# Decoder block on eight cores: steps of attention ahead of the wait for the own bank, splits of x behind them, weighed x in pairs of column tiles

## The chip, the cores and the metric

The kernel is one program on eight cores of one Trainium2 chip. It computes a whole decoder block for 512 tokens of 2048 features. Cores 0 to 3 are one die, 4 to 7 the other. The metric is the device time of the slowest core, in microseconds.

## The reference, cut to what matters

```python
def reference(x, ...):
    h = x
    mix = hybrid_mixer(rms_norm(h, pre_mix_g), w_in, ...)
    h = h + rms_norm(mix, post_mix_g)
    ff = (silu(rms_norm(h, pre_ffn_g) @ w_gate) * (... @ w_up)) @ w_down
    return h + rms_norm(ff, post_ffn_g)

def hybrid_mixer(xn, ...):
    qa, fa, ia, ga, qb, kc, vc, ks, vs, kw, vw, nsa_g, merge_a, merge_b = split(xn @ w_in)
    oa = hgrn2_mixer(qa, fa, ia, ga)      # gated linear recurrence, 8 heads of 128
    ya = (norm(oa) * silu(ga)) @ w_proj_a
    ob = nsa_mixer(qb, kc, vc, ...)       # compressed, selected and window attention,
    yb = ob @ w_proj_b                    # 16 heads of 64, 4 heads of keys
    return (sigmoid(merge_a) * ya + sigmoid(merge_b) * yb) @ w_out
```

All is float32. With 512 tokens, the selected blocks and the window both come to causal attention over all tokens. The kernel writes the recurrence as weights over earlier tokens, `att` below, and so takes the input projection `ia` of a weighed x: it first weighs x by `att` (one tile of 128 features at a time), and then multiplies the weighed x by the columns of `w_in` for `ia`.

## The kernel before

**Who does what.** Each core finishes 64 tokens of its own. What all later tokens need (forget gates, keys, values, their compressed forms) it computes itself for all 512 tokens, so it needs nothing of the other cores. Each core streams all weights it needs through its own memory, 512 units of 512 KB; a step of the stream is written as block.unit, so mb2.0 is the first unit of block mb2. TensorE's program is one loop over the list STREAM; ScalarE's and VectorE's programs loop over the same list and do at each unit what their function `side` has for it. Nothing else sets the order: an engine runs its list in order, and semaphores tie the lists together.

**Two forms of matmul.** Units of the blocks C, F0, F1, K, V and of x itself (X0 to X7, from `x_tok`) are split: ScalarE rounds a unit to `w_hi` (`split_hi`, L1080) and VectorE takes the rest, `w_lo` (L1435), in rings of 3. TensorE then multiplies three times, hi by hi, hi by lo and lo by hi, each with 128 columns of weights and 512 moving columns. The blocks of the own tokens (qa, sg, ma, qb, mb, later pb, pa, o, g, u, d) are not split: `own_whole` multiplies a unit in full float32, two halves of 64 rows each for even and odd tiles of the contraction. A C, F0, F1, K or V unit is followed by as many own units as `ROUNDS` says, one number for each of its eight units.

**The own bank.** Blocks qa to mb3 all gather in bank 4 of PSUM, eight units to a block. When the last unit is done, ScalarE moves one half of the rows away (L1117) and VectorE joins the other to it (for mb: L1811, `merge_gates_first` for mb0 and mb1, `merge_gates_second` for mb2 and mb3). The first unit of the next block must not write the bank sooner, so TensorE waits on `own_taken` at unit 0 of each block (L990). It does that ahead of `own_whole`, which first calls `side` and then issues the unit's matmuls.

**Steps of attention.** 16 steps (8 pairs of heads, two each) stand in `side` at the units that `STEP_AT` names: mb1.5, 1.6, 1.7, all of mb2 and mb3, and two at X0. At step k TensorE turns the probabilities of step k-3 (L618), computes the values of step k-5 (out to `ob` by VectorE's copy, L1714), and then the score of step k (bank 6), which waits until ScalarE has read the score before it (`exp_done`). Behind a score, VectorE takes the maximum (`negmax`, L1550), ScalarE exponentiates (L1151), VectorE scales (`probs`, L1560).

**x weighed and projected.** `weigh_x(d)` makes the weighed tile d: 12 matmuls of `att_hi` or `att_lo` with the split of unit X(d/2). ScalarE takes it out (`take_weighed`, L1193). `project(u, d)` multiplies it by unit I d: 16 matmuls of 64 rows. For d below 12 a unit of pb follows each I unit. Today weigh_x(d+2) stands behind that pb unit, and for d of 12 and 13 behind the I unit; the splits of X units are issued ahead of `side` on both engines, ten units ahead of the unit itself or when the unit two splits earlier comes (`splits_at`).

**Slots.** SP's queue issues a load as soon as its slot is free. Slots come free by `unit_done` of the unit that held them before, or when a region of other data has been read for the last time (`RING_GROWS`, `PASSING`): at V7 the ring gets 16 places, at I15 (`Y_FREE`) the places 0, 4, 8 and 112 KB. Units follow each other in one ring of places, so one load that waits holds up all behind it.

Of the kernel before, what the change touches and what calls it, by code (L numbers as in the profile page):

```python
# [35 lines left out]
DT = D // P  # L36
# [96 lines left out]
def turn_places():  # L133
# [18 lines left out]
    [("mb1", 5), ("mb1", 6), ("mb1", 7)] + [(b, q) for b in AFTER_ROUNDS for q in range(8)] + [("X", 0), ("X", 0, 1)])}  # L152
# [28 lines left out]
    (Y_FREE, [0, 4, 8, 112]),  # L181
# [56 lines left out]
def hybrid_block(nc, w, x_t, x_tok, x_own, w_gate, vecs, consts, mask, rope_k, pe, w2, b2, g_post, g_postf, out):  # L238
    with ExitStack() as ctx:
# [323 lines left out]
        def _(pe_):  # L563
# [388 lines left out]
            def own_whole(u, name, q, tokens, bank, last_q):  # L952

                side(name, q, 0)
                pe_.wait_ge(landed[lands[u]], landed_at[u])
                for j in range(2):
                    done = mm(ps[OWN * j:OWN * (j + 1), bank, :], tokens[:, 2 * q + j, :],
                              raw[slot_of[u]][:, j * T:(j + 1) * T], q == 0, q == last_q)
                    done.then_inc((even_done, unit_done)[j], 1)
# [22 lines left out]
            for u, (name, q) in enumerate(STREAM):  # L982
                if name in ROUND_NAMES:
                    all_tokens(u, name, q)
                elif name in OWN_BLOCKS:
# [3 lines left out]
                    if q == 0:  # L989
                        pe_.wait_ge(own_taken, n - 1 if name in OWN_BANK else n)  # L990
                    if name[:2] == "pb":
                        if name == "pb0" and q == 0:
                            pe_.wait_ge(o_ready, PAIRS)
                        own_whole(u, name, q, OBF, OWN_BANK[name], 3)
                        d = 4 * FILLERS.index(name) + q
                        if d < 12:
                            weigh_x(d + 2)
                    else:
                        own_whole(u, name, q, XO, 4, 7)
                elif name == "X":  # L1000
                    if q == 0:
                        side(name, 0, 0)
                        weigh_x(0)
                        side(name, 0, 1)
                        weigh_x(1)
                elif name == "I":
                    side(name, q, 0)
                    project(u, q)
                    if q >= 12 and q + 2 < DT:
                        weigh_x(q + 2)  # L1010
# [55 lines left out]
        def _(act):  # L1066
# [166 lines left out]
            def side(name, q):  # L1233
# [91 lines left out]
                if here == ("X", 0):  # L1325
                    take_weighed(0)
                    take_weighed(1)
                if name == "I" and q + 2 < DT:
                    take_weighed(q + 2)
# [86 lines left out]
            for u, (name, q) in enumerate(STREAM):  # L1416
                for n in splits_at(u):
                    split_hi(n)
                side(name, q)
            norm_square(ps[0:OWN, 3, :], 2, 3, d_sq, d_summed)  # L1420
# [3 lines left out]
        def _(dve):  # L1424
# [408 lines left out]
            for u, (name, q) in enumerate(STREAM):  # L1833
                for n in splits_at(u):
                    split_lo(n)
                side(name, q)
            dve.wait_ge(d_sq, 4)
# [122 lines left out]
```

## Time and profile before

| what | value |
|---|---|
| median of 3 runs | 958.32 us (958.0 to 958.46) |
| the profiled execution itself | 957.79 us |
| its span, core 6, the slowest | 956.0 us |
| spans of the other cores | 950.1 to 954.5 us |
| busy share PE, PEld, DVE, ACT | 88%, 47%, 27%, 21% |
| moved by DMA | 277.33 MB, mean 290 GB/s |
| chain that ended last | PE 62%, DMA 33%, DVE 2%, ACT 2% |

PE is TensorE's matmuls, PEld its weight loads, DVE VectorE, ACT ScalarE, SP the engine that issues the loads. A row of the timeline gives start, duration of one (or of a run of like instructions, x4), engine, line, what it writes and reads, and in brackets the idle time ahead of it and who ended it. Matmuls overlap, so a duration is longer than the distance to the next start; where the text counts pace, it takes starts. PEclk is the granted clock of TensorE in parts of 2.4 GHz, DMA the busy share of the core's 16 DMA engines.

### The profile page before, as it was taken

How to read it: one execution, taken by the hardware profiler on the slowest of the kernel's cores; microseconds unless marked ns; L12 is line 12 of the kernel's file. 1: busy time of each engine (PE TensorE's matmuls, PEld its weight loads, DVE VectorE, ACT ScalarE, POOL GpSimd, SP SyncE). 2: the span in 40 equal slices, each digit the busy share in tenths (PEclk: the TensorE clock that was granted, in tenths of full speed). 3: DMA queues.
4: the chain of work that ended last, by engine and by line, in shares of the span. 5: the costliest groups of instructions: out<-in, count | busy, mean ns of one | idle time of the engine just before them, and what ended most of it. 6: DMA issues, size and time to landing. Idle time of an engine off the chain costs nothing.

```text
span 956.0 us, 11083 instructions; the slowest of 8 cores (950.1 to 956.0 us)
## 1 busy us (share of the span) xinstructions
PE 845.1 (88%) x4411; PEld 448.2 (47%) x4411; DVE 254.1 (27%) x434; ACT 204.1 (21%) x325; POOL 26.9 (3%) x26
## 2 busy tenths in 40 slices
PE   8999999999999998999998999999677667776765
PEld 7767786556665674556673344333222222211111
DVE  4666453224444453451213111000000000000001
ACT  4624342112222132453321222010000001000000
POOL 4401000000000000000000000000000000000000
PEclk8999999999999999999999998999999999999998
DMA  8947657888876558987998999999999999999996
GB/s 263 328 146 243 198 199 219 246 287 282 291 238 220 185 190 256 342 285 268 329 332 294 328 347 346 321 341 344 332 336 350 326 341 344 332 340 337 339 337 220
DMA packets 60834, 277.33 MB, mean 290 GB/s; under 512 B 7056, under 2 KB 7216, under 8 KB 45616
## 3 DMA queue, kind: packets, MB, share of 16 engines
q1 hardware_dynamic: 60176, 274.52, 85.6%
q0 software_dynamic: 608, 2.11, 0.9%
q8 instruction: 35, 0.57, 0.3%
q14 instruction: 15, 0.12, 0.1%
HBM read 275.03 MB, written 0.52 MB: 288 GB/s over the span
## 4 chain that ended last, share of the span: by engine, by line
PE 62%; DMA 33%; DVE 2%; ACT 2%; issue 1%; DVEq 0%; SPq 0%; ACTq 0%
PE ps L565 60%; DMA w_raw<-in_w 33%; ACT w_hi L1080 1%; PE ps L618 1%; DVE w_lo L1435 1%; DVEq L1430 0%; DVE y L1845 0%; DVE own_out L1799 0%; ACT own_out L1350 0%; ACT own_out L1117 0%; DVE negmax L1550 0%; ACT probs L1151 0%; DVE merge_gates_first L1801 0%; ACT junk L1226 0%; PE ps L797 0%
## 5 line engine op out<-in xcount | busy, mean ns | idle before, releaser
L565 PE MATMUL ps<-w_raw,h_gained 128*64 128x512 f32 x704 | 169.6, 616 | 41.9 <-DMA w_raw<-in_w 41.8
L565 PE MATMUL ps<-w_raw,hidden 128*64 128x512 f32 x352 | 92.7, 645 | 39.1 <-DMA w_raw<-in_w 38.9
L565 PEld LDWEIGHTS ps<-w_raw,h_gained 128*64 128x64 f32 x704 | 46.5, 139 | 146.5 <-issue 80.7
L1435 DVE TENSOR_TENSOR w_lo<-w_raw,w_hi 128x1024 fp32r<-128x1024 f32 x56 | 73.4, 1310 | 155.2 <-ACT w_hi L1080 154.7
L565 PE MATMUL ps<-x_hi,w_hi 128*128 128x512 f32 x256 | 103.7, 411 | 6.0 <-ACT w_hi L1080 3.2
L565 PE MATMUL ps<-w_raw,own_x 128*64 128x512 f32 x448 | 106.5, 609 | 0.0
L565 PE MATMUL ps<-x_lo,w_hi 128*128 128x512 f32 x256 | 99.7, 395 | 0.0
L565 PE MATMUL ps<-x_hi,w_lo 128*128 128x512 f32 x256 | 98.7, 390 | 0.0
L1080 ACT ACTIVATE w_hi<-w_raw 128x1024 fp32r<-128x1024 f32 x56 | 59.2, 1057 | 158.9 <-DMA w_raw<-in_w 123.0
L565 PEld LDWEIGHTS ps<-w_raw,hidden 128*64 128x64 f32 x352 | 23.9, 143 | 105.4 <-DMA w_raw<-in_w 72.6
L565 PEld LDWEIGHTS ps<-x_hi,w_hi 128*128 128x128 f32 x256 | 49.0, 192 | 28.1 <-DVE w_lo L1435 8.1
L1782 DVE TENSOR_SCALAR up_out<-ps,rstd_h 128x512 f32<-128x512 f32 x11 | 8.3, 751 | 194.8 <-PE ps L565 194.8
L565 PEld LDWEIGHTS ps<-w_raw,own_x 128*64 128x64 f32 x448 | 28.7, 137 | 52.7 <-issue 52.7
L565 PEld LDWEIGHTS ps<-x_lo,w_hi 128*128 128x128 f32 x256 | 49.0, 191 | 9.5
L565 PEld LDWEIGHTS ps<-x_hi,w_lo 128*128 128x128 f32 x256 | 48.0, 188 | 10.3
L1389 ACT ACTIVATE own_out<-ps,rstd_h 128x512 f32<-128x512 f32 x11 | 7.6, 687 | 166.2 <-PE ps L565 166.2
L565 PE MATMUL ps<-w_raw,merged 128*64 128x512 f32 x128 | 31.3, 597 | 0.0
L1823 DVE TENSOR_TENSOR y<-ps,g_postf 64x512 f32<-64x512 f32 x4 | 2.7, 682 | 103.0 <-ACT junk L1226 103.0
L1407 ACT ACTIVATE own_out<-ps 128x512 f32<-128x512 f32 x4 | 2.4, 597 | 126.0 <-PE ps L565 126.0
L565 PE MATMUL ps<-w_hi,x_hi 128*128 128x512 f32 x64 | 26.9, 421 | 2.3 <-DVE w_lo L1435 2.3
L565 PE MATMUL ps<-att_hi,w_hi 128*128 128x512 f32 x64 | 26.9, 420 | 0.0
L565 PE MATMUL ps<-att_lo,w_hi 128*128 128x512 f32 x64 | 25.2, 393 | 0.0
(290 smaller groups left out, 856.3 us busy)
## 6 DMA issues: line engine op xcount, KB each, us to landing
w_raw<-in_w SPq DMA_DIRECT2D x268, 512.0 KB, 9.6
w_raw<-in_w SPq DMA_DIRECT2D x118, 1024.0 KB, 27.3
x_in<-in_x_t SPq DMA_DIRECT2D x8, 512.0 KB, 13.0
w_raw<-in_x_tok SPq DMA_DIRECT2D x8, 512.0 KB, 11.6
cmp_in_k<-cmp_in_k POOLq DMA_DIRECT2D x2, 256.0 KB, 5.1
cmp_in_v<-cmp_in_v POOLq DMA_DIRECT2D x2, 256.0 KB, 6.5
rope_k<-in_rope_k POOLq DMA_DIRECT2D x1, 512.0 KB, 7.2
x_own<-in_x_own POOLq DMA_DIRECT2D x1, 512.0 KB, 5.7
```

Source lines behind the costliest of these rows:

```text
L565: return nc.tensor.matmul(o, l, r, start=start, stop=stop, skip_group_check=True)
L618: o = nc.tensor.transpose(ps[:, 5, c * P:(c + 1) * P], PB[k % 3][:, c * P:(c + 1) * P], ident)
L1080: act_fn(whi[n % SPLIT_RING][:], raw[r], ACT.Copy).then_inc(hi_ready, 1)
L1389: act_fn(og[j % 2][:], ps[:, 4 * (j % 2), :], ACT.Identity, scale=rh[:]).then_inc(gate_out, 1)
L1407: act_fn(ob[j % 2][:], ps[:, j % 2, :], ACT.Copy).then_inc(d_out, 1)
L1435: tt(low[r], raw[r], whi[p][:].bitcast(F32), SUB).then_inc(lo_ready, 1)
L1782: ts(ou[j % 2][:], ps[:, 4 * (j % 2) + 1, :], rh[:], None, MUL).then_inc(up_out, 1)
L1823: tt(Y[:, j * T:(j + 1) * T], ps[0:OWN, 2 + j % 2, :], GPF[:, j * T:(j + 1) * T], MUL).then_inc(d_gained, 1)
```

## The change

1. `ROUNDS`: the own units of qa0 stand behind C3 (two), C5 (two), C6 (two) and C7 (two), where they stood behind C2 to C5 (one each), C6 and C7 (two each).
2. `STEP_AT`: the first step stands at mb1.4 instead of mb1.5; the second and third stay.
3. `own_whole` takes the number for `own_taken` and waits for it behind `side` and ahead of the unit's matmuls.
4. ScalarE and VectorE issue the split of an X unit behind `side` of the unit at which it is due; the other splits stay ahead.
5. At X(q) both its tiles are weighed one after the other, and the two I units with their pb units follow. ScalarE takes both tiles at X(q).
6. The places 0, 4 and 8 KB come free at X7 instead of I15.

```diff
--- before.py
+++ after.py
@@ -60,7 +60,7 @@
 
 
 ROUNDS = (
-    ("C", ("qa0",), (0, 0, 1, 1, 1, 1, 2, 2)),
+    ("C", ("qa0",), (0, 0, 0, 2, 0, 2, 2, 2)),
     ("F0", ("qa1", "w1k", "w1v"), (0, 4, 0, 4, 0, 4, 0, 4)),
     ("F1", ("sg0", "sg1", "ma0", "ma1"), (0, 8, 0, 8, 0, 8, 0, 8)),
     ("K", ("qb0", "qb1", "ma2", "ma3"), (0, 8, 0, 8, 0, 8, 0, 8)),
@@ -149,7 +149,7 @@
 STEPS = 2 * PAIRS
 
 STEP_AT = {place: n for n, place in enumerate(
-    [("mb1", 5), ("mb1", 6), ("mb1", 7)] + [(b, q) for b in AFTER_ROUNDS for q in range(8)] + [("X", 0), ("X", 0, 1)])}
+    [("mb1", 4), ("mb1", 6), ("mb1", 7)] + [(b, q) for b in AFTER_ROUNDS for q in range(8)] + [("X", 0), ("X", 0, 1)])}
 
 PARTS = ["cmp0", "cmp1", "q"]
 
@@ -178,7 +178,8 @@
     (LAST_KEYS_FREE, [Z_AT + 44]),
     (QUERIES_FREE, [Z_AT + 48, 121, Z_AT + 68]),
     (HEADS_FREE, [Z_AT + 72]),
-    (Y_FREE, [0, 4, 8, 112]),
+    (("X", 7), [0, 4, 8]),
+    (Y_FREE, [112]),
 )
 
 PASSING = (
@@ -949,9 +950,11 @@
                             done.then_inc(bank_done, 1)
                 done.then_inc(unit_done, 1)
 
-            def own_whole(u, name, q, tokens, bank, last_q):
+            def own_whole(u, name, q, tokens, bank, last_q, taken=0):
 
                 side(name, q, 0)
+                if taken:
+                    pe_.wait_ge(own_taken, taken)
                 pe_.wait_ge(landed[lands[u]], landed_at[u])
                 for j in range(2):
                     done = mm(ps[OWN * j:OWN * (j + 1), bank, :], tokens[:, 2 * q + j, :],
@@ -986,28 +989,20 @@
                     n = OWN_BLOCKS.index(name)
                     if name == "qa0":
                         pe_.wait_ge(xo_ready, q + 1)
-                    if q == 0:
-                        pe_.wait_ge(own_taken, n - 1 if name in OWN_BANK else n)
                     if name[:2] == "pb":
                         if name == "pb0" and q == 0:
                             pe_.wait_ge(o_ready, PAIRS)
-                        own_whole(u, name, q, OBF, OWN_BANK[name], 3)
-                        d = 4 * FILLERS.index(name) + q
-                        if d < 12:
-                            weigh_x(d + 2)
+                        own_whole(u, name, q, OBF, OWN_BANK[name], 3, 0 if q else n - 1)
                     else:
-                        own_whole(u, name, q, XO, 4, 7)
+                        own_whole(u, name, q, XO, 4, 7, 0 if q else n)
                 elif name == "X":
-                    if q == 0:
-                        side(name, 0, 0)
-                        weigh_x(0)
-                        side(name, 0, 1)
-                        weigh_x(1)
+                    side(name, q, 0)
+                    weigh_x(2 * q)
+                    side(name, q, 1)
+                    weigh_x(2 * q + 1)
                 elif name == "I":
                     side(name, q, 0)
                     project(u, q)
-                    if q >= 12 and q + 2 < DT:
-                        weigh_x(q + 2)
                 elif name in ("w1k", "w1v"):
                     hidden_cmp(u, ("w1k", "w1v").index(name), q)
                 elif name in LATE:
@@ -1322,11 +1317,9 @@
                         round_keys(int(what[1]))
                 if here in PARTS_AT:
                     round_att(PARTS_AT.index(here))
-                if here == ("X", 0):
-                    take_weighed(0)
-                    take_weighed(1)
-                if name == "I" and q + 2 < DT:
-                    take_weighed(q + 2)
+                if name == "X":
+                    take_weighed(2 * q)
+                    take_weighed(2 * q + 1)
                 if here == SIGMOID_AT:
 
                     act.wait_ge(own_taken, OWN_BLOCKS.index("mb3") + 1)
@@ -1414,9 +1407,13 @@
             round_x(1)
             split_hi(1)
             for u, (name, q) in enumerate(STREAM):
-                for n in splits_at(u):
+                ahead = [n for n in splits_at(u) if STREAM[SPLIT_UNITS[n]][0] != "X"]
+                for n in ahead:
                     split_hi(n)
                 side(name, q)
+                for n in splits_at(u):
+                    if n not in ahead:
+                        split_hi(n)
             norm_square(ps[0:OWN, 3, :], 2, 3, d_sq, d_summed)
             norm_root(2)
 
@@ -1831,9 +1828,13 @@
             rest_x(1)
             split_lo(1)
             for u, (name, q) in enumerate(STREAM):
-                for n in splits_at(u):
+                ahead = [n for n in splits_at(u) if STREAM[SPLIT_UNITS[n]][0] != "X"]
+                for n in ahead:
                     split_lo(n)
                 side(name, q)
+                for n in splits_at(u):
+                    if n not in ahead:
+                        split_lo(n)
             dve.wait_ge(d_sq, 4)
             nc.vector.tensor_reduce(tot[:, 2:3], ssq[:, 2, :], AX.X, ADD).then_inc(tot_ready, 1)
             gain_down(3)
```

TensorE at the end of mb1 and the start of mb2, before; `own_x` is the own tokens' x, `probs` the probabilities, `mask_bf` begins a score, `keys_..` are the keys' halves.

```order
L565 MATMUL ps<-w_raw_49,own_x 64x512 [waits unit_landed8]
L565 MATMUL ps<-w_raw_49,own_x 64x512
L618 MATMUL ps<-consts,probs_167 128x128 [waits p_ready,turn_taken,own_taken]
L618 MATMUL ps<-consts,probs_167 128x128 x3
L565 MATMUL ps<-mask_bf,ident_bf 128x512 [waits exp_done,keys_parts_ready,parts_lo_ready]
L565 MATMUL ps<-keys_lo_over_hi_162,q_hi_first 128x512
L565 MATMUL ps<-keys_lo_over_hi_162,q_lo 128x512
L565 MATMUL ps<-w_raw_49,own_x 64x512 [waits unit_landed0]
L565 MATMUL ps<-w_raw_49,own_x 64x512
```

The same place, after.

```order
L566 MATMUL ps<-w_raw_49,own_x 64x512 [waits unit_landed8]
L566 MATMUL ps<-w_raw_49,own_x 64x512
L619 MATMUL ps<-consts,probs_167 128x128 [waits p_ready,turn_taken]
L619 MATMUL ps<-consts,probs_167 128x128 x3
L566 MATMUL ps<-mask_bf,ident_bf 128x512 [waits exp_done,keys_parts_ready,parts_lo_ready]
L566 MATMUL ps<-keys_lo_over_hi_162,q_hi_first 128x512
L566 MATMUL ps<-keys_lo_over_hi_162,q_lo 128x512
L566 MATMUL ps<-w_raw_49,own_x 64x512 [waits unit_landed0,own_taken]
L566 MATMUL ps<-w_raw_49,own_x 64x512
```

The wait for `own_taken` has moved from the turn of the probabilities, over the score, to the first matmul of mb2.0.

VectorE at mb2.6 and mb2.7, before; `w_lo` is the rest of X0, `negmax` begins the work on a score, `ob` is the copy of the values, `merge_gates_second` the join at the end of mb2.

```order
L1560 TENSOR_SCALAR probs_168<-probs_168,rsum 128x512
L1435 TENSOR_TENSOR w_lo_50<-w_raw_49,w_hi_67 128x1024 [waits hi_ready]
L1550 TENSOR_REDUCE negmax<-ps 128x1 [waits s_done]
L1556 RECIPROCAL rsum<-expsum 128x1 [waits exp_done]
L1558 TENSOR_TENSOR rsum<-rsum,gates 128x1
L1560 TENSOR_SCALAR probs_169<-probs_169,rsum 128x512
L1714 COPY ob<-ps 128x64 [waits v_done,v_done_first]
L1550 TENSOR_REDUCE negmax<-ps 128x1 [waits s_done]
```

The same place, after.

```order
L1557 TENSOR_SCALAR probs_168<-probs_168,rsum 128x512
L1547 TENSOR_REDUCE negmax<-ps 128x1 [waits s_done]
L1553 RECIPROCAL rsum<-expsum 128x1 [waits exp_done]
L1555 TENSOR_TENSOR rsum<-rsum,gates 128x1
L1557 TENSOR_SCALAR probs_169<-probs_169,rsum 128x512
L1432 TENSOR_TENSOR w_lo_50<-w_raw_49,w_hi_67 128x1024 [waits hi_ready]
L1711 COPY ob<-ps 128x64 [waits v_done,v_done_first]
L1547 TENSOR_REDUCE negmax<-ps 128x1 [waits s_done]
```

`w_lo` has moved from ahead of mb2.6's maximum to behind its `probs`, ahead of mb2.7's copy of `ob`.

TensorE in the middle of X, before: `weighed_x` is an I unit, `ob` a pb unit, `att_..` the weighing of the next tile (12 in a row).

```order
L565 MATMUL ps<-att_hi,w_lo_50 128x512
L565 MATMUL ps<-w_raw_49,weighed_x_74 64x128 [waits weighed_x_ready,unit_landed24]
L565 MATMUL ps<-w_raw_49,weighed_x_74 64x128 x7
L565 MATMUL ps<-w_raw_49,ob 64x512 [waits unit_landed4]
L565 MATMUL ps<-w_raw_49,ob 64x512
L565 MATMUL ps<-att_hi,w_hi_68 128x512 [waits weighed_x_ready,lo_ready]
L565 MATMUL ps<-att_lo,w_hi_68 128x512
```

The same block, after.

```order
L566 MATMUL ps<-att_hi,w_lo_50 128x512
L566 MATMUL ps<-w_raw_49,weighed_x_73 64x128 [waits weighed_x_ready,rdiag_ready]
L566 MATMUL ps<-w_raw_49,weighed_x_73 64x128 x7
L566 MATMUL ps<-w_raw_49,ob 64x512 [waits unit_landed23,own_taken,o_ready]
L566 MATMUL ps<-w_raw_49,ob 64x512
L566 MATMUL ps<-w_raw_49,weighed_x_74 64x128 [waits weighed_x_ready,unit_landed24]
L566 MATMUL ps<-w_raw_49,weighed_x_74 64x128 x7
L566 MATMUL ps<-w_raw_49,ob 64x512 [waits unit_landed4]
L566 MATMUL ps<-w_raw_49,ob 64x512
L566 MATMUL ps<-att_hi,w_hi_68 128x512 [waits weighed_x_ready,lo_ready]
L566 MATMUL ps<-att_lo,w_hi_68 128x512
```

Two I units and two pb units stand in a row between runs of 24 weighing matmuls, where one of each stood between runs of 12.

## Rows read from the trace of the kernel before

**Rows 1.** Chain of waits, slowest core (6): start us, us, what

```profile
572.74 84.99 PE ps L565 x401
657.73 28.12 DMA w_raw<-in_w
```

**Rows 2.** Windows, core 6: us, five engines busy (x), PEclk, DMA share, GB/s

```profile
376.00:382.00 6.00, 5.83 (x20) 2.66 (x22) 1.84 (x6) 1.97 (x4) 0.00 (x0) 0.72 1.01 300
...
400.00:410.00 10.00, 8.07 (x60) 4.09 (x59) 3.83 (x10) 3.44 (x8) 0.00 (x0) 0.83 1.01 381
410.00:500.00 90.00, 89.22 (x663) 58.66 (x663) 24.14 (x42) 34.24 (x51) 0.00 (x0) 1.00 0.88 304
500.00:530.00 30.00, 25.38 (x142) 11.85 (x140) 9.02 (x17) 4.49 (x14) 1.03 (x2) 0.94 0.84 282
530.00:940.00 410.00, 327.76 (x1430) 111.45 (x1431) 24.48 (x45) 32.80 (x68) 0.49 (x1) 0.97 1.00 339
```

**Rows 3.** Windows, core 4, the same columns

```profile
410.00:500.00 90.00, 89.23 (x661) 59.69 (x658) 20.83 (x34) 33.10 (x54) 0.00 (x0) 1.00 0.91 306
500.00:530.00 30.00, 24.84 (x126) 10.28 (x124) 11.23 (x21) 3.50 (x8) 1.03 (x2) 1.00 1.00 314
```

**Rows 4.** Timeline, TensorE, C: start us, us, engine line op out<-in [idle before]

```profile
31.17 0.39 PE L565 MATMUL ps<-x_hi,w_lo 128*128 128x512 f32 x1
...
35.96 0.39 PE L565 MATMUL ps<-x_hi,w_lo 128*128 128x512 f32 x1
...
37.29 0.50 PE L565 MATMUL ps<-x_hi,w_hi 128*128 128x512 f32 x1
```

**Rows 5.** Timeline, TensorE, four own units in a row

```profile
329.47 3.65 PE L565 MATMUL ps<-w_raw,own_x 128*64 128x512 f32 x16
```

**Rows 6.** Timeline, TensorE, mb1.4 and the second score

```profile
362.74 1.08 PE L565 MATMUL ps<-w_raw,own_x 128*64 128x512 f32 x4
...
366.49 0.38 PE L565 MATMUL ps<-mask_bf,ident_bf 128*128 128x512 bf16 x1 [0.68 <-ACT probs L1151]
```

**Rows 7.** Timeline, TensorE, mb2.0 and mb2.1

```profile
376.17 0.66 PE L618 MATMUL ps<-consts,probs 128*128 128x128 f32 x4 [1.93 <-DVE merge_gates_first L1811]
...
377.63 1.75 PE L565 MATMUL ps<-w_raw,own_x 128*64 128x512 f32 x4
...
381.67 1.08 PE L565 MATMUL ps<-w_raw,own_x 128*64 128x512 f32 x4
```

**Rows 8.** Timeline, TensorE, mb2.6, mb2.7, mb3.0 and mb3.1

```profile
397.53 1.08 PE L565 MATMUL ps<-w_raw,own_x 128*64 128x512 f32 x4
...
400.54 1.08 PE L565 MATMUL ps<-w_raw,own_x 128*64 128x512 f32 x4
403.55 0.33 PE L565 MATMUL ps<-probs_cmp_t,v_cmp 32*64 32x64 f32 x4 [1.93 <-DVE merge_gates_second L1811]
...
406.33 1.98 PE L565 MATMUL ps<-w_raw,own_x 128*64 128x512 f32 x4
...
410.36 1.08 PE L565 MATMUL ps<-w_raw,own_x 128*64 128x512 f32 x4
```

**Rows 9.** Timeline, the split of X0 (VectorE), a wait in mb3 (TensorE)

```profile
396.79 1.22 DVE L1435 TENSOR_TENSOR w_lo<-w_raw,w_hi 128x1024 fp32r<-128x1024 f32 x1 [0.92 <-ACT w_hi L1080]
...
418.38 0.33 PE L565 MATMUL ps<-probs_cmp_t,v_cmp 32*64 32x64 f32 x4 [0.67 <-DVE ob L1714]
```

**Rows 10.** Timeline, TensorE, one round of X

```profile
437.83 0.50 PE L565 MATMUL ps<-att_hi,w_hi 128*128 128x512 f32 x1
...
440.79 1.09 PE L565 MATMUL ps<-w_raw,weighed_x 128*64 128x128 f32 x16
441.71 1.03 PE L565 MATMUL ps<-w_raw,ob 128*64 128x512 f32 x4
442.67 0.50 PE L565 MATMUL ps<-att_hi,w_hi 128*128 128x512 f32 x1
```

**Rows 11.** Timeline, ScalarE, an eviction of weighed x

```profile
436.05 0.69 ACT L1193 ACTIVATE weighed_x<-ps,vecs 128x512 f32<-128x512 f32 x1 [2.89 <-PE ps L565]
```

## The prediction

> **What bounds the kernel now.** I read the chain of waits first, because busy shares say nothing about which engine sets the end. Its long pieces up to 657.7 us are TensorE's (the longest, 85.0 us, from 572.74 on), and from 657.73 on they are loads of `w_raw` [rows 1]. The reader is to see a hand-over: up to somewhere past 500 us TensorE sets the pace, behind it the stream of weights does.
>
> The second view is the busy time by stretch, for the DMA column [rows 2]. From 530 to 940 us the DMA engines are busy all the time (1.00, 339 GB/s). The bytes of a run are fixed, so from there the end moves only as the stream's start moves. Before that the stream has holes: 12% of the 90 us from 410 on (10.8 us) and 16% of the 30 us from 500 on (4.8 us). A load waits there for a slot that TensorE has not yet emptied. Work of TensorE that is done sooner before some 525 us closes or shifts such holes, and each closed microsecond is one off the end. On core 4 the stretch from 500 on has no hole, but 9% of 410 to 500 (8.1 us) is open [rows 3], so that core has something to win back too. The clock column has the third fact: 0.72 at 376 to 382 us and 0.83 at 400 to 410 us on core 6, and 1.00 over 410 to 500.
>
> The rest is the timeline of TensorE where the change touches it. Each term below is time on TensorE before that, and I count it one to one at the end.
>
> **The change, part by part.**
>
> *Units of qa0 in pairs.* Four lone qa0 units between tiles of C become two pairs: two round trips between the two forms of matmul go. In a C tile matmuls start 0.228 us apart (31.17 to 35.96 is 21 of them). From the last of the tile to the first of the next, over one own unit, it is 1.33 us [rows 4]. An own unit among its like takes 0.86 us, (3.65 - 1.08) / 3 [rows 5]. So 1.33 - 0.23 - 0.86 = 0.25 us belong to the switch, and the first matmul behind it takes 0.50 instead of 0.39 us: 0.35 us together. Two of them: **0.7 us** (0.4 if the longer first matmul is no loss of its own). The load order changes with it: C3's weights come two loads sooner, F0's first come behind C5, some 4 us later, but are not read before the tile C7 is done. I cost that at nothing. If it were late, the first tile of F0 would wait for it.
>
> *A rule that speaks against this term.* The rows show that a switch costs 0.25 to 0.35 us [rows 4, 5]. The Trainium skill ("TensorE: Matmul & The Clock Gate", Part 2, step 1) says that TensorE pulls weight loads ahead of matmuls in flight, "So *next* tile's weights load while *this* tile's matmul runs". By that alone a switch would be free, and this term and the one on the pairs of X would be zero. The trace doesn't agree for a switch of form.
>
> *First step at mb1.4.* From mb1.4's own unit (362.74) to the second score (366.49) it is 3.75 us, of which 0.68 us is a wait for the first step's exponentials [rows 6]. Now the first score stands ahead of that unit and a whole further unit (mb1.5) lies between the scores: the wait goes and one switch with it, 0.68 + 0.25 = **0.9 us** (0.7 to 1.0). mb2's and mb3's steps stay where they were.
>
> *Step's work ahead of the wait for the own bank.* At mb2.0 TensorE idles 1.93 us until VectorE has joined mb1's halves. Only then come the turn of the probabilities and the score, 1.46 us up to the own unit at 377.63 [rows 7]. Those 1.46 us now fit in the 1.93 us, and only the own unit waits: it starts at 376.17. **1.5 us.** What is late next is the score's own wait for the last exponentials, some 0.2 us, which is inside this gap. Then comes the clock. Behind the idle the own unit takes 1.75 instead of 1.08 us and the step 4.04 us (377.63 to 381.67); the granted clock of that stretch is 0.72, so part of it ran at 1.2 instead of 2.4 GHz. At full clock this step without values takes 0.96 (an own unit, as in [rows 10]) + 1.46 (turn and score) + a wait of 0.2, 2.6 us by estimate: **1.4 us** more, and 0 if the clock falls anyway.
>
> At mb3.0 the pattern returns: idle 1.93 us up to 403.55, own unit at 406.33 and the next at 410.36, 4.03 us later, where a full-clock step takes 3.01 us (397.53 to 400.54) [rows 8]. Without the wait the own unit would come 3.33 us (such a step plus the 0.3 us of compressed values) behind 400.54, at 403.9. But the split of X0 now stands behind mb2.6's step on ScalarE and VectorE. Its `w_lo` (1.22 us) used to run in VectorE's slack ahead of the maximum [rows 9]. Now it waits for a `w_hi` that itself waits for mb2.6's exponentials, and mb2.7's copy of `ob`, maximum and join queue behind it. I estimate the join 1.0 us later than today, the own unit at 404.5: **1.8 us** (2.5 if nothing is pushed, 0.6 if the push is twice as long). The clock gives **1.0 us** more (4.03 - 3.01), or 0.
>
> *Split of X1 behind mb3.3.* Its `w_lo` today makes TensorE wait 0.67 us for `ob` [rows 9]. Moved, it pushes the maximum of mb3.4 instead, and by mb3.6 TensorE waits for the same copy again. **0.2 us** (0 to 0.7).
>
> *X and I in pairs.* Today one round takes 4.84 us (437.83 to 442.67): 2.96 us from the first weighing matmul to the projection, 0.92 us, then the pb unit with 0.96 us [rows 10]. Twelve matmuls at 0.23 us would be 2.76 us, and a pb unit among its like 0.86 us: 0.20 + 0.10 = 0.3 us for each return trip. 15 runs of weighing matmuls become 8, 7 trips less: **2.0 us** (1.4 to 2.5). What covers the evictions: that of the even tile runs beside the weighing of the odd one (2.76 us), that of the odd one beside a projection and a pb unit (1.8 us); after d = 12 only beside one projection (0.92 us), which today's eviction of 0.69 us [rows 11] just fits. ScalarE's two sigmoids of the gates with their table loads stand between two evictions today, in one of these rounds, and no round waits for them; between the first pair and the second they have the longer stretch of a pair. If the cover went, the price would be the excess, seven times.
>
> *Places 0, 4 and 8 KB freed at X7 instead of I15.* The stream gets three slots about 3 us sooner near 500 us, where it then meets the wait for pa2's unit all the same. Nothing.
>
> **Sum.** Core 6: 0.7 + 0.9 + 1.5 + 1.4 + 1.8 + 1.0 + 0.2 + 2.0 = 9.5 us. The clock term at mb2.0 is core 6's bad luck; a core without it gains 8.1 us. The time is that of the slowest of eight, so I take the middle, 8.8 us. The profiled execution took 957.8 us (span 956.0), so 949.0; the median of the runs shown is 0.5 us above it: **949.5 us**.
>
> **The rivals.**
> 1. *The stream doesn't follow.* TensorE is 8 to 9 us sooner, but holes of the stream between 410 and 500 us close only by half. For: core 4 has no hole after 500, so it can win only from those. Against: they are waits for slots, which come sooner. Gain: the first two terms (1.6 us, ahead of 410 us), plus half of the 8.1 us of holes: 5.7 us, 952.6 us.
> 2. *The waits come back.* The late splits push the joins so far that mb3.0 yields 0.6 us and the clock falls as before: 0.7 + 0.9 + 1.5 + 0 + 0.6 + 0 + 0 + 2.0 = 5.7 us, also 952.6 us. For: the joins are still waited for, by the own unit instead of the turn. Against: the 0.67 us wait at 418.38 [rows 9] lies in a stretch at full clock [rows 2], so short waits need not cost it.
> 3. *A switch is free* (the skill's rule above, here as: matmuls of either form follow each other at their own pitch): gain 8.8 - 0.7 - 2.0 - 0.3 = 5.8 us, 952.5 us. Against: [rows 4, 10].
> 4. *Slower: the pairs starve.* In each pair TensorE waits for the eviction of the odd tile, and the clock falls behind each wait as at mb2.0. Price: 0.7 us of wait and 1.4 us of low clock, seven times, 14.7 us against the 6.8 us won elsewhere: 957.8 + 7.9 + 0.5 = 966 us. It decides from 1.0 us a pair. Against: the cover above.
> 5. *The change does more than I count:* every bound at its good end, 0.7 + 1.0 + 1.5 + 1.4 + 2.5 + 1.0 + 0.7 + 2.5 = 11.3 us, 947 us.
>
> **Chances.** Forecast 0.55, rival 1 0.13, rival 2 0.14, rival 3 0.04, rival 4 0.04, rival 5 0.06, and 0.04 that nothing of it reaches the end (a change within 0.2%, 1.9 us, which is about what a measurement can tell from none). Faster: 0.92. Same: 0.04. Slower: 0.04. The range is 947.0 us (rival 5) to 953.5 us (the lower sum of rivals 1 to 3, and some 0.9 us for the slowest core).
>
> **What would show it.** In the profile afterwards: TensorE's waits for the joins of `merge_gates` below 0.6 us; no stretch below 0.9 clock at 374 to 382 and 400 to 410 us; rounds of X of 9.4 us for two tiles (today 9.7); the turn of `merge_gates_first` ahead of pa2 8 to 9 us sooner than today; a DMA share of 0.95 or more over 410 to 500. Wrong would be: TensorE sooner by 8 us at that turn and the end by less than 5 (rival 1), waits on `ob` or `probs` in place of the joins (rival 2), or a wait on `weighed_x` (rival 4).

## The result

The changed kernel takes 0.9904 of the time before (95% interval 0.9878 to 0.993); the median of its comparable runs is 948.1 us, against 949.5 us forecast. In two later sets of runs, each beside the kernel before, the same kernel came to 0.9896 (0.9873 to 0.9919) and 0.989 (0.9842 to 0.9937). In some executions of either kernel the cores of a die have a low clock and the time is some per cent longer; these are left out of all times and ratios here.

The profiled execution took 953.75 us. The mean granted clock of TensorE was 0.943 to 0.951 on cores 0 to 5 and 0.976 on cores 6 and 7, so the rows below are of core 6 (span 939.2 us, 956.0 before). The page of the slowest core, and the windows of core 6 over the places of [rows 2] (the own units at mb2.0 and mb3.0 lie 12 and 16 us sooner there; 9.9 us of that lie ahead of V, where this core had been late before, so the spans of single cores aren't compared):

```profile
span 951.8 us, 11083 instructions; the slowest of 8 cores (937.5 to 951.8 us)
PE 71%; DMA 25%; DVE 2%; ACT 1%; issue 0%; DVEq 0%; SPq 0%; ACTq 0%
```

```profile
355.00:370.00 15.00, 14.69 (x174) 8.09 (x171) 6.42 (x17) 5.24 (x13) 0.00 (x0) 1.00 1.01 372
370.00:376.00 6.00, 6.00 (x58) 3.25 (x56) 3.04 (x9) 2.75 (x6) 0.00 (x0) 1.00 0.96 330
390.00:400.00 10.00, 9.77 (x88) 5.38 (x89) 6.75 (x18) 5.62 (x12) 0.00 (x0) 1.00 1.02 336
410.00:500.00 90.00, 86.39 (x592) 58.49 (x592) 17.87 (x26) 27.14 (x43) 0.00 (x0) 0.98 0.98 326
500.00:530.00 30.00, 28.44 (x112) 9.20 (x113) 5.78 (x10) 4.74 (x8) 1.53 (x3) 0.89 0.94 311
530.00:940.00 410.00, 320.54 (x1396) 108.14 (x1391) 25.84 (x48) 30.85 (x66) 0.00 (x0) 0.96 0.97 328
```

Two columns are to be read. The clock is 1.00 where it was 0.72 and 0.83. And the DMA share from 410 to 500 us rose from 0.88 to 0.98, from 304 to 326 GB/s: the holes of [rows 2] are closed there but for 2% (on the other seven cores the share is 1.00, where it was 0.87 to 0.91). From 500 to 530 us it rose from 0.84 to 0.94. The 0.97 of the last row is no new hole: the kernel ends at 939.2 us, and up to 923 us the share is 1.00 as before. The page's chain has more PE and less DMA than before (62% and 33%) because it is that of a core with a low clock; in a second execution of the same kernel without that it is PE 60%, DMA 34%.

TensorE's timeline of core 6 at the places of [rows 4], [rows 6, 7], [rows 8], [rows 9] and [rows 10]:

```profile
43.83 0.39 PE L566 MATMUL ps<-x_hi,w_lo 128*128 128x512 f32 x1
44.15 1.94 PE L566 MATMUL ps<-w_raw,own_x 128*64 128x512 f32 x8
46.01 0.50 PE L566 MATMUL ps<-x_hi,w_hi 128*128 128x512 f32 x1
...
365.29 1.08 PE L566 MATMUL ps<-w_raw,own_x 128*64 128x512 f32 x4 [0.22 <-DVE merge_gates_first L1808]
...
386.68 1.08 PE L566 MATMUL ps<-w_raw,own_x 128*64 128x512 f32 x4
...
390.51 1.08 PE L566 MATMUL ps<-w_raw,own_x 128*64 128x512 f32 x4 [0.23 <-DVE merge_gates_second L1808]
...
393.44 1.08 PE L566 MATMUL ps<-w_raw,own_x 128*64 128x512 f32 x4
...
399.70 1.08 PE L566 MATMUL ps<-w_raw,own_x 128*64 128x512 f32 x4
...
406.57 0.33 PE L566 MATMUL ps<-probs_cmp_t,v_cmp 32*64 32x64 f32 x4 [0.39 <-DVE ob L1711]
...
408.04 1.08 PE L566 MATMUL ps<-w_raw,own_x 128*64 128x512 f32 x4
...
422.13 0.50 PE L566 MATMUL ps<-att_hi,w_hi 128*128 128x512 f32 x1
...
427.84 1.09 PE L566 MATMUL ps<-w_raw,weighed_x 128*64 128x128 f32 x16
428.76 1.03 PE L566 MATMUL ps<-w_raw,ob 128*64 128x512 f32 x4
429.62 1.04 PE L566 MATMUL ps<-w_raw,weighed_x 128*64 128x128 f32 x16
430.49 1.03 PE L566 MATMUL ps<-w_raw,ob 128*64 128x512 f32 x4
431.45 0.50 PE L566 MATMUL ps<-att_hi,w_hi 128*128 128x512 f32 x1
```

The two waits of 1.93 us for a join are 0.22 and 0.23 us now, at the own unit instead of the turn and the values. The wait for `ob` is 0.39 us (0.67 before), the wait for the first step's exponentials is gone. The own units at 386.68, 390.51, 393.44, 399.70 and 408.04 us are mb2.7, mb3.0, mb3.1, mb3.3 and mb3.6. Two tiles of x take 9.32 us (422.13 to 431.45), against twice 4.84.

The same count over all eight cores, as medians of the distance between the starts of two instructions, is what the experiments are read by. From V on it differs by some 0.1 us between runs of one kernel. Ahead of 290 us it differs by several us from core to core in every kernel (loads come late), so of C only the single rows are used.

| TensorE, us | before | changed | forecast |
|---|---|---|---|
| first V tile to the recurrence's past (mb1.7) | 70.8 | 69.8 | 0.9 less |
| from there to mb2's first turn | 7.8 | 5.8 | 1.5 less |
| from there to the first compressed values | 5.8 | 5.6 | 0 to 1.4 less |
| from there to the first weighing matmul | 46.7 | 43.1 | 3.0 less |
| from there to the last unit of I | 72.7 | 70.1 | 2.0 less |

With the 0.7 us of C that is 10.1 us. Before, the third stretch was 5.2 us on four cores, 6.5 us on three (core 6 among them, at the low clock) and 8.0 us on one; now it is 5.6 us on all. So the four cores that had kept their clock behind mb2.0 take 0.4 us more in this stretch, and the other four 0.9 to 2.4 us less. Medians of stretches don't add up to the median of the whole: core by core, the change from the first V tile to the last unit of I is 8.7 to 8.8 us on three cores and 10.0 to 10.3 us on five, core 6 among them, 0.7 us of C not counted.

### The profile page after: what moved, and what is told of

The parts are those of the page before. It is cut to its first block, busy times and chain, and to the rows that moved or that the text cites. A ratio compares the mean times of both kernels' runs of the same rounds, so it can differ in the third digit from the quotient of the medians.

```text
span 951.8 us, 11083 instructions; the slowest of 8 cores (937.5 to 951.8 us)
## 1 busy us (share of the span) xinstructions
PE 866.8 (91%) x4411; PEld 456.8 (48%) x4411; DVE 256.5 (27%) x434; ACT 203.9 (21%) x325; POOL 26.7 (3%) x26
## 4 chain that ended last, share of the span: by engine, by line
PE 71%; DMA 25%; DVE 2%; ACT 1%; issue 0%; DVEq 0%; SPq 0%; ACTq 0%
PE ps L566 70%; DMA w_raw<-in_w 25%; PE ps L619 1%; ACT w_hi L1075 0%; DVE w_lo L1432 0%; DVEq L1427 0%; ACT probs L1146 0%; DVE y L1846 0%; DVE own_out L1796 0%; ACT own_out L1343 0%; ACT own_out L1112 0%; DVE merge_gates_first L1798 0%; DVE negmax L1547 0%; ACT junk L1221 0%; ACT att_hi L1174 0%
## 5 line engine op out<-in xcount | busy, mean ns | idle before, releaser
L566 PE MATMUL ps<-w_raw,h_gained 128*64 128x512 f32 x704 | 180.1, 656 | 26.3 <-DMA w_raw<-in_w 26.3
L566 PEld LDWEIGHTS ps<-w_raw,h_gained 128*64 128x64 f32 x704 | 50.2, 147 | 137.2 <-issue 91.3
L566 PE MATMUL ps<-w_raw,own_x 128*64 128x512 f32 x448 | 104.3, 600 | 0.4 <-DVE merge_gates_second L1808 0.2
L566 PEld LDWEIGHTS ps<-w_raw,hidden 128*64 128x64 f32 x352 | 24.1, 145 | 106.1 <-DMA w_raw<-in_w 70.1
L566 PE MATMUL ps<-w_raw,merged 128*64 128x512 f32 x128 | 41.5, 761 | 0.0
## 6 DMA issues: line engine op xcount, KB each, us to landing
w_raw<-in_w SPq DMA_DIRECT2D x268, 512.0 KB, 10.3
```

The lines of the kernel that those rows point to most:

```text
L566: return nc.tensor.matmul(o, l, r, start=start, stop=stop, skip_group_check=True)
```

## The experiments

Below, the end is given twice: as the ratio of the times, which are those of the slowest core, and as the median span of the undisturbed cores (all core records of the timed runs with a mean clock of 0.965 or more), less the same for the kernel before in the same set of runs. There were three sets: all_again to single, slow_x to oa_ahead, and the rest. The second figure scatters less: for the changed kernel it was -10.2 and -9.6 us in two sets. But c_two_runs and places_late, whose TensorE takes the same time as the changed kernel's from V to I15, came to -12.0 and -8.6 us, so a difference of 1 us within a set, or of 2 us between sets, shows nothing.

**The changed kernel again.**

> The changed kernel once more, as the measure for the others. Both theories: 948 us, TensorE at the last unit of I at about 484 us (495.9 us before; medians of the eight cores).

Ratio 0.9896. TensorE's stretches are those of the table; undisturbed cores 944.1 us against 954.3, -10.2 us. Time (951.1 us) and last unit of I (486.5 us) came 2.5 to 3 us later than expected; the kernel before was also slower in this set, 961.1 us.

**The wait ahead of the step's work again.**

```diff
             def own_whole(u, name, q, tokens, bank, last_q, taken=0):
-                side(name, q, 0)
                 if taken:
                     pe_.wait_ge(own_taken, taken)
+                side(name, q, 0)
```

> The changed kernel with one part undone: TensorE waits for the own bank ahead of the step's work again. Theory (idle of TensorE ahead of 500 us counts one to one): the 1.9 us waits for the joins at mb2.0 and mb3.0 come back, with the low clock behind them on some cores; TensorE reaches the last unit of I 4 to 5.5 us later (488 to 490 us) and the end comes at 952 to 954 us. Rival (the wait had only been moved, the own unit waits for the same join): under 1.5 us later, end within 1.5 us of the changed kernel.

Ratio 0.9954 (0.9937 to 0.9971), undisturbed cores -2.3 us: of 10.2 us this part holds 7.9 (5.0 us by the times of the slowest core, 956.1 against 951.1). TensorE's stretches from the past on: 7.8, 6.5 and 48.2 us, 8.1 us more than in the changed kernel. So the theory holds, and the rival falls; but I had said 4 to 5.5 us on TensorE, and an end by 954 us. VectorE and TensorE of core 6 at mb3.0, and the window over it:

```profile
390.64 1.23 DVE L1432 TENSOR_TENSOR w_lo<-w_raw,w_hi 128x1024 fp32r<-128x1024 f32 x1 [0.92 <-ACT w_hi L1075]
391.79 0.22 DVE L1711 COPY ob<-ps 128x64 f32<-128x64 f32 x1
...
394.06 0.69 DVE L1808 TENSOR_TENSOR merge_gates_second<-ps,own_out 64x512 f32<-64x512 f32 x1 [0.59 <-ACT own_out L1112]
390.98 1.08 PE L566 MATMUL ps<-w_raw,own_x 128*64 128x512 f32 x4
394.81 0.48 PE L566 MATMUL ps<-probs_cmp_t,v_cmp 32*64 32x64 f32 x4 [2.75 <-DVE merge_gates_second L1808]
...
398.89 1.98 PE L566 MATMUL ps<-w_raw,own_x 128*64 128x512 f32 x4
390.00:402.00 12.00, 9.25 (x60) 5.08 (x59) 5.09 (x12) 3.84 (x8) 0.00 (x0) 0.72 0.95 321
```

The wait is 2.75 us, not 1.93, on all eight cores: the late split pushes the join by 0.8 us, where the prediction had 1.0. And on core 6 the clock falls to 0.72 over the stretch of the wait and what follows it. In the changed kernel the same late split is there, and the own unit waits 0.23 us, because turn, values and score (388 to 390.5 us) now stand in front of it.

**The splits ahead of the steps again.**

```diff
-                ahead = [n for n in splits_at(u) if STREAM[SPLIT_UNITS[n]][0] != "X"]
+                ahead = splits_at(u)
```

The same line is changed for ScalarE and for VectorE.

> The changed kernel with one part undone: the splits of X0 and X1 stand ahead of the steps again. My theory of the prediction: at mb3.0 this gives back some 0.7 us (the join of mb2 is not pushed), in mb3 the wait for the copy of ob (0.67 us) returns; together TensorE at X0 within 0.5 us of the changed kernel, end within 1 us. Rival (the late splits are what made mb3 quick, since its part gained 3.6 us where I had 3.0): TensorE at X0 1 to 2 us later, end 1 to 2 us later.

TensorE reaches the weighing 0.1 us later, undisturbed cores -10.6 us; no ratio, as only one of its six runs is comparable (949.6 us). VectorE's split of X0, then TensorE's own units mb2.7, mb3.0, mb3.3 and mb3.6 and its wait in mb3 (core 6):

```profile
385.14 1.23 DVE L1432 TENSOR_TENSOR w_lo<-w_raw,w_hi 128x1024 fp32r<-128x1024 f32 x1 [0.92 <-ACT w_hi L1075]
388.90 1.08 PE L566 MATMUL ps<-w_raw,own_x 128*64 128x512 f32 x4
...
392.24 1.08 PE L566 MATMUL ps<-w_raw,own_x 128*64 128x512 f32 x4
...
401.44 1.08 PE L566 MATMUL ps<-w_raw,own_x 128*64 128x512 f32 x4
403.18 0.33 PE L566 MATMUL ps<-probs_cmp_t,v_cmp 32*64 32x64 f32 x4 [0.67 <-DVE ob L1711]
...
410.27 1.08 PE L566 MATMUL ps<-w_raw,own_x 128*64 128x512 f32 x4
```

Two halves cancel. From mb2.7 to mb3.0 it is 3.34 us here and 3.83 us in the changed kernel, where the late split of X0 pushes the join: 0.49 us lost by it. From mb3.3 to mb3.6 it is 8.83 us here, with the 0.67 us wait for `ob` back, and 8.34 us in the changed kernel: 0.49 us won by the late split of X1. So the part is worth nothing together with the wait behind the step, and cost 1.5 us with the wait ahead of it (48.2 against the 46.7 of the kernel before, which has early splits).

**One tile of x at a time again.** `weigh_x(d + 2)` behind the pb unit, and `take_weighed` at the I units, as before.

> The changed kernel with one part undone: weighed x and its projections one tile at a time. Theory (a round trip between the two forms of matmul costs 0.3 to 0.4 us, and a microsecond of TensorE ahead of 500 us is one at the end): the stretch from the first weighing matmul to the last unit of I takes 72.8 us instead of 70.1, the end comes 2.7 us later, at 950.7 us. Rival 1 (the stream of weights doesn't follow): the stretch is longer by the same 2.7 us, the end by less than 1. Rival 2 (the gain in X came from the clock or the slots): the stretch stays within 1 us.

The stretch takes 72.7 us again, 2.6 more; one round is 4.84 us. Undisturbed cores -8.4 us, 1.9 us behind the changed kernel; there is no ratio, as too few of its runs are comparable. Rival 2 falls. Rival 1 had the end less than 1 us later; 1.9 us is nearer to the 2.7 of the theory, but with a scatter of some 1 us this doesn't settle it.

**TensorE later by 8.3 us, and sooner by 14.7 us.**

```diff
-                for c in range(NT):
+                for c in [c for _ in range(4 if d == 0 else 1) for c in range(NT)]:
```

> The changed kernel, with the 12 matmuls that weigh the first tile of x issued four times over: 36 more at 0.23 us, 8.3 us more on TensorE at 414 to 430 us, ahead of which nothing changes. Theory (the end has two bounds that lie close together, TensorE up to some 500 us and a stream of weights that runs without a hole from 360 us on; the part undone in wait_first cost TensorE 8.1 us and the end 5.5): the last unit of I 8.3 us later, holes in the DMA share of 410 to 500 us again (0.91 to 0.93), the end 5 to 6.5 us later than all_again. Rival 1 (one to one): the end 8.3 us later. Rival 2 (the stream alone counts): under 2 us.

```diff
                     mm(o, hi_x[:, s], AH[:, c, :], c == 0, False)
-                    mm(o, hi_x[:, s], AL[:, c, :], False, False)
```

> The changed kernel without the matmuls of att_lo with w_hi when x is weighed (so the weights of the recurrence lose their low part): 64 matmuls of 0.23 us less, 14.7 us less on TensorE between 414 and 484 us. Theory (the stream has no hole left from 360 us on, so TensorE's time there no longer sets the end): TensorE waits for loads in X or behind it, and the end comes at most 2 us sooner than all_again. Rival (one to one, as the prediction counted): 14 us sooner, 934 to 937 us.

Windows of core 6, first of the slower, then of the quicker kernel:

```profile
410.00:500.00 90.00, 87.77 (x616) 63.06 (x612) 16.17 (x24) 26.63 (x43) 0.00 (x0) 1.00 0.92 305
500.00:530.00 30.00, 27.07 (x122) 10.19 (x123) 7.91 (x14) 2.96 (x5) 1.03 (x2) 0.94 0.96 289
```

```profile
410.00:500.00 90.00, 85.50 (x637) 53.17 (x639) 25.53 (x42) 31.78 (x53) 1.03 (x2) 0.98 1.00 334
```

The slower kernel: TensorE 8.2 us later, the holes are back (0.92), ratio 1.0007 (0.9973 to 1.0041), undisturbed cores -2.0 us, 8 us less than the changed kernel won in its set: one to one, and my 5 to 6.5 was too little. The quicker: TensorE 14.6 us sooner, the stream full, undisturbed cores -11.9 us. That is 1.7 us beyond the changed kernel, whose figure is of another set, and nothing beyond c_two_runs (-12.0, below), which is of the same set and has all these matmuls.

By the slowest core it looks otherwise. The ratio is 0.9814 (0.974 to 0.9887), the three comparable times are 944.0 to 945.0 us, against 951.1 for the changed kernel in its set and 951.8 for c_two_runs; my theory allowed 2 us. The cores' records say where this comes from: in the comparable runs of this set, cores with a mean clock of 0.93 to 0.96 have a median span of 938.0 us in the quicker kernel (4 records), 947.1 us in c_two_runs (8) and 957.1 us in the kernel before (23). So on cores at a low clock TensorE's time still seems to count where the others have reached the floor. With four records and no experiment on it, that is not shown.

**Two runs of qa0 instead of four.**

```diff
-    ("C", ("qa0",), (0, 0, 0, 2, 0, 2, 2, 2)),
+    ("C", ("qa0",), (0, 0, 0, 0, 0, 0, 6, 2)),
```

> The changed kernel with the eight units of qa0 behind C6 (six) and C7 (two), two runs in place of four. Theory (0.4 us for a round trip between the two forms of matmul): the end of C and all of TensorE up to 500 us 0.8 us sooner than all_again; as the stream's slots there come with TensorE, all of it reaches the end, 0.8 us or 0.08%, hardly more than this can measure. Rival (part of the 0.8 us that the change won in C was the load order): no change at the end of C, or later, because C5 to C7 now wait for loads.

Nothing was won on TensorE behind C, and two switches saved in C meet a new wait there. Core 3, the end of C, TensorE and then ScalarE:

```profile
55.20 0.36 PE L566 MATMUL ps<-ones,square_sum_own 128*128 128x1 f32 x2
...
61.31 1.16 PE L566 MATMUL ps<-rstd_diagonal,ones 128*128 128x128 f32 x8 [1.80 <-DVE rstd_diagonal L1610]
57.88 1.06 ACT L1075 ACTIVATE w_hi<-w_raw 128x1024 fp32r<-128x1024 f32 x1 [10.93 <-DMA w_raw<-in_w]
58.85 0.25 ACT L1243 ACTIVATE std<-ps,eps 128x5 f32<-128x5 f32 x1
```

The sums of squares are done at 55.6 us. But ScalarE's root of them (L1243) stands behind the split of F0's first unit, whose load now comes behind six units of qa0 and is waited for until 57.88. So `rstd_diagonal` is late, and TensorE waits for it, 0.20 to 1.80 us on seven of the eight cores; from the sums of squares to the matmuls with it there are 5.1 us as a median, and 4.2 us on every core of the changed kernel. The rival is nearer: it is the load order, at the end of C rather than at C5 to C7. Ratio 0.9883 (0.9816 to 0.995), undisturbed cores -12.0 us.

**oa ahead of the join of pb3.** VectorE's two operations on oa at pb3.3 instead of pa0.0.

```diff
-                if here == ("pa0", 0):
+                if here == ("pb3", 3):
                     dve.wait_ge(ot_turned, 1)
```

> The changed kernel with VectorE's two operations on oa ahead of the join of pb3's halves, behind which they stood: TensorE's wait of 3.11 us for oa ahead of pa0 becomes 1.7 us. Theory (the stream without a hole sets the end): TensorE at pa0 1.4 us sooner, the end within 0.7 us of all_again. Rival (one to one): the end 1.4 us sooner.

> oa_ahead once more, directly beside the changed kernel. There TensorE came 3.1 us sooner behind pa3 (1.55 us less of waiting, and the units behind the wait no longer at the low clock), and the undisturbed cores ended 2.2 us sooner, measured against the kernel before of each call. Theory (half or more of TensorE's gain still reaches the end, since the holes that are left lie at 500 to 530 us, where this wait is): 1.5 to 3 us below all_third. Rival (without a hole in the stream nothing is left to gain, as for fast_x, where 14.6 us of TensorE gave 1.7): within 1 us of all_third.

> The changed kernel once more, beside the next three on the same chip. TensorE's stretches as in all_again: 43.1 us from the first compressed values to the weighing, 70.1 us from there to the last unit of I. Its time 1.0% below the kernel before.

Core 1 of all_again (the changed kernel), then core 1 of oa_again; the last row of each is the window 485 to 505 us:

```profile
493.38 7.07 PE L566 MATMUL ps<-w_raw,oa 128*64 128x512 f32 x24 [3.10 <-DVE oa L1744]
500.95 1.10 PE L566 MATMUL ps<-consts,merge_gates_first 128*128 128x64 f32 x8 [0.50 <-DVE merge_gates_first L1798]
485.00:505.00 20.00, 16.39 (x88) 6.69 (x86) 6.24 (x13) 3.23 (x13) 0.49 (x1) 0.91 0.96 330
```

```profile
493.72 5.37 PE L566 MATMUL ps<-w_raw,oa 128*64 128x512 f32 x24 [1.55 <-DVE oa L1744]
499.60 1.10 PE L566 MATMUL ps<-consts,merge_gates_first 128*128 128x64 f32 x8 [0.50 <-DVE merge_gates_first L1798]
485.00:505.00 20.00, 17.44 (x108) 7.90 (x106) 7.23 (x14) 3.92 (x13) 1.03 (x2) 1.00 1.00 323
```

The wait halves. From its end to the turn of `merge_gates_first` the same six units take 5.9 instead of 7.6 us, at a clock of 1.00 instead of 0.91 in the window: 3.2 us of TensorE for two moved operations. Not every core wins that much: behind 3.10 us of idle, 18 of 24 cores of the changed kernel's three traces took 1.3 to 2.8 us longer over these units, six took 5.9 us; behind 1.55 us all 16 cores took 5.9. As medians oa_again is 2.2 us quicker than all_third here.

The end: ratios 0.9858 (0.9794 to 0.9922) for oa_ahead and 0.9863 (0.982 to 0.9906) for oa_again. Undisturbed cores of oa_ahead -12.4 us, beside -12.0 for c_two_runs in its set; of oa_again -10.9 us, beside -9.6 for the changed kernel. The 1.2 us of the second lie between the two theories and within the scatter, so neither falls. It is the version with the lowest ratio of those that compute everything, 0.3% to 0.4% below the changed kernel, and by that not shown to be faster.

**The late wait alone, on the kernel before.** Only part 3 of the change.

> The kernel before with one part done alone: the wait for the own bank behind the step's work. Nothing else is changed, so the splits of x stand ahead of the steps and x is weighed tile by tile. Theory (idle time of TensorE counts one to one as long as the stream has holes, and the place of the splits doesn't matter once the wait is behind the step): 2.0 to 2.3 us less up to the first compressed values and 3.6 us less from there to the weighing (46.7 to 43.1 us), the end 5.5 to 6 us sooner than the kernel before. Rival (the part needs the late splits): under 2.5 us less in the second stretch, end 4 us sooner or less.

Core 6, the own unit at mb2.0 and the window:

```profile
374.68 1.08 PE L565 MATMUL ps<-w_raw,own_x 128*64 128x512 f32 x4 [0.22 <-DVE merge_gates_first L1811]
410.00:500.00 90.00, 89.46 (x659) 59.74 (x659) 20.05 (x37) 31.73 (x52) 0.00 (x0) 1.00 0.98 327
```

TensorE: 5.8, 5.6 and 43.2 us, 5.8 us less than before, of which 3.5 in the last stretch; the rival falls. Ratio 0.992 (0.9887 to 0.9953), undisturbed cores -5.1 us, where 5.5 to 6 were expected. This one part closes the holes between 410 and 500 us all but 2% on core 6, and all but 3% on any core.

**The three places at I15 again.** `(Y_FREE, [0, 4, 8, 112])`, part 6 undone.

> The changed kernel with one part undone: the places 0, 4 and 8 KB come free at I15 again instead of X7. Theory (the three slots come some 3 us sooner and the stream meets another wait for TensorE there all the same): the same time within 1 us, the same DMA share over 500 to 530 us. Rival (the part is worth what its three loads of 1.5 us would fill): 2 to 4 us slower than all_third, with a hole between 485 and 500 us.

Ratio 0.9893 (0.9843 to 0.9943) beside 0.989; undisturbed cores -8.6 beside -9.6 us; the DMA share of 485 to 500 us is 1.00 on core 4. The difference of 1 us is within the scatter: the part gives nothing that can be measured.

## Where the end follows TensorE, and where it stops

TensorE's stretches ahead of the last unit of I, the undisturbed cores' ends, both less the kernel before, and the ratio of the times of the slowest core:

| kernel | TensorE, us | end, us | ratio |
|---|---|---|---|
| slow_x | -1.9 | -2.0 | 1.0007 |
| wait_first | -2.0 | -2.3 | 0.9954 |
| late_wait_only | -5.8 | -5.1 | 0.992 |
| single | -7.5 | -8.4 | none |
| changed | -10.1 | -10.2, -9.6 | 0.9896, 0.989 |
| places_late | -10.1 | -8.6 | 0.9893 |
| c_two_runs (C not counted again) | -10.1 | -12.0 | 0.9883 |
| oa_again (3.0 of it behind I15) | -13.1 | -10.9 | 0.9863 |
| fast_x | -24.7 | -11.9 | 0.9814 |

On the undisturbed cores it is one to one up to 10 us, within a scatter of 1 to 2 us, and then a floor near 11 to 12 us. The DMA share of 410 to 500 us on core 6 goes with it: 0.88 before, 0.92 in slow_x and in wait_first, 0.98 in late_wait_only and the changed kernel, 1.00 in fast_x. The prediction read 8.1 to 10.8 us of holes there and up to 4.8 us behind 500; the floor lies within their sums, and the change takes nearly all of it. For the slowest core, by which the kernel is measured, the ratio of fast_x doesn't show such a floor.

## Why the prediction held, step by step

- **Bound and stream.** Right: the end moved with TensorE as long as there were holes. Rival 1 (the stream doesn't follow) falls for this change, and is what happens on undisturbed cores from there on.
- **qa0 in pairs, 0.7 us.** Right to the rows: over two own units it is 2.18 us from the last matmul of a tile to the next (43.83 to 46.01), where twice [rows 4] is 2.66. Less one pace of 0.23 that is 0.25, and 0.1 for the first matmul. What C as a whole won can't be read, as its loads come at other times on each core.
- **First step at mb1.4, 0.9 us.** 1.0 us.
- **mb2.0, 1.5 us and the clock.** Right in both cases that the sum kept apart: on core 6 2.0 us up to the turn and 0.9 behind it, together the 2.9 us forecast with the clock; on the four cores that had kept their clock 2.0 less 0.4, 1.6 us for the 1.5 forecast. With the wait gone no core shows the low clock there; with the wait put back six do (the third stretch of wait_first is 6.5 to 8.0 us on them, 5.2 us on two).
- **mb3.0 and X1, 3.0 us.** Each term was sized a little too small, 3.6 us in all. On core 6: mb3.0's own unit 1.96 us (5.79 from mb2.7 before, 3.83 now; 1.8 forecast), the clock behind it 1.1 us (4.03 and 2.93; 1.0 forecast), X1's split 0.5 us (8.83 and 8.34 from mb3.3 to mb3.6; 0.2 forecast). The push of the join by the late split was on the path, as priced: 3.83 us against 3.34 with early splits, 0.5 us for the 0.6 to 0.7 of the prediction. Missed was that the parts aren't additive: the late splits cost 1.5 us without the late wait, and with it X1's gain cancels X0's loss.
- **X in pairs, 2.0 us.** The largest miss of a term: 2.6 us, 0.37 a return trip where 0.3 was priced. The weighing gives the 0.21 us forecast (5.71 us for 24 matmuls, 2 times 2.96 before), but the four units behind it take 3.61 instead of 3.76 us: the second I unit and the first pb unit save as well (0.87 and 0.86 us), so 0.15 and not 0.10. The Trainium skill's rule ("TensorE: Matmul & The Clock Gate", Part 2, step 1), by which the weights of what comes next load under the running matmul, would have made the pairs worth nothing; single and the rows above show 0.37 us, and the measurement decides. What in the switch costs it wasn't tried.
- **Places.** Nothing, as forecast.
- **The sum.** 10.1 us measured on TensorE, 8.8 forecast. Most of the difference is in X in pairs (0.6) and in mb3.0 with X1 (0.6). On core 6 it is 10.9 us for 9.5, on the three cores with the least loss before 9.4 to 9.5 for 8.1. The end is 948.1 us and 949.5 forecast.
- **Rivals.** No wait for `weighed_x` over 0.25 us appeared, so the pairs don't starve (rival 4); a switch isn't free (rival 3); the waits came back as 0.2 us each (rival 2). Rival 5 (the change does more, 11.3 us, 947.0 us) isn't excluded by the time: 948.1 lies between it and the forecast, and the interval of the ratio is 5 us wide. TensorE's 10.1 us also lie between the two. The first step and the pairs of X reached rival 5's values, mb3.0 (1.96 us for 2.5) and X1 (0.5 for 0.7) did not.
- **Signs.** The waits for the joins are 0.22 and 0.23 us, the clock behind them is 1.00, two tiles take 9.32 us, the DMA share is 0.98 or more on every core, and the turn of `merge_gates_first` comes 8.0 to 11.9 us sooner as the median of the cores in three executions: all as listed, but for the 11.9 us of the first execution, in which most cores had also come to V sooner.

## What to carry to other kernels

A wait should stand directly ahead of the instruction that needs it, behind everything on that engine that doesn't: that alone gave 0.8% here (0.5 to 1.1%), of 1.0% for the whole change. Before TensorE's time is cut in a kernel whose second half is a stream, add up the holes of the DMA share: here their sum was near what undisturbed cores could win. An experiment that leaves work out finds such a floor for the price of one run (14.6 us of TensorE here, for 0 to 1.7 us on those cores), but it has to be read on the slowest core too, whose time came 7 us below the changed kernel's. And when two parts of a change touch the same wait, undo each alone and do one alone; here one of them was worth nothing beside the other.

## What the runs showed that I had not expected

The clock's loss behind a wait was larger than the wait's own part in some places, and the same wait cost it on some cores only. Behind 1.93 us of idle at mb2.0 four of eight cores lost 1.3 to 2.8 us; with 2.75 us at mb3.0 the window of 12 us over it had a clock of 0.72 on core 6; behind 3.10 us ahead of pa0 18 of 24 cores lost 1.3 to 2.8 us, and behind 1.55 us there none of 16. And gathering units into fewer runs moves the loads behind them: qa0's six units behind C6 saved two switches and lost up to 1.8 us in a wait, because a split that waited for its load stood ahead of a root on ScalarE.
